# Down product before the next gate and up product in the expert pairs of a two-block model

## The diff under test

In `pairs_tensor` the down product of pair p-1 goes ahead of the gate and up product of pair p. In `pairs_vector` and `pairs_scalar` the copies of the down result move ahead of the product and the SiLU, and on ScalarE the issue of the next down weights goes with them.

```diff
         for pr in range(first, last):
             p, quad, odd = pr - first, pr // 2, pr % 2
             q = quad - quads[0]
+            if p:
+                self.down(t, sem, first, pr - 1)
             t.wait_ge(*self.gather_copied(sem, 4 * q + 2))
             t.wait_ge(*self.gather_copied(sem, 4 * q + 3))
             if p >= 2:
                 t.wait_ge(sem["hid"], p - 1)
             self.up(t, sem, first, pr)
-            if p:
-                self.down(t, sem, first, pr - 1)
             t.wait_ge(sem["hid"], p + 1)
...
+            if p:
+                self.keep_y(v, sem, p - 1)
             v.wait_ge(sem["act"], p + 1)
             b = self.hid[p % 2][:, 0:DE]
             v.do.tensor_tensor(b, b, m.bank[p % 2][:, DE:2 * DE], ALU.mult).then_inc(sem["hid"], 1)
             if not odd and quad + 1 < quads[1]:
                 self.choose(v, sem, quad + 1, quads[0])
-            if p:
-                self.keep_y(v, sem, p - 1)
...
+            if p:
+                self.keep_y_scalar(a, sem, p - 1)
+            if p and not first:
+                for block in range(2 * p + 2, min(2 * p + 4, EXPERTS)):
+                    self.load_down(a, block)
             a.wait_ge(sem["up"], 2 * p + 2)
             if p >= 2:
                 a.wait_ge(sem["low"], 2 * p - 2)
             a.do.activation(self.hid[p % 2][:, 0:DE], m.bank[p % 2][:, 0:DE], ACT.Silu).then_inc(sem["act"], 1)
-            if p:
-                self.keep_y_scalar(a, sem, p - 1)
             a.wait_ge(sem["hid_turned"], p + 1)
             a.do.activation(self.hid[p % 2][:, DE:2 * DE], m.bank[2][:, 0:DE], ACT.Copy).then_inc(sem["hid_ready"], 1)
-            if p and not first:
-                for block in range(2 * p + 2, min(2 * p + 4, EXPERTS)):
-                    self.load_down(a, block)
```

## What the kernel has to compute

```python
def expert_block(args):
    tok, e = args
    xb = h_pad[tok]
    hid = jax.nn.silu(xb @ w_gate[e]) * (xb @ w_up[e])
    return hid @ w_down[e]
...
out = (out.reshape(p_rows, d_).astype(jnp.float32) * buf_gate[:, None]).astype(h.dtype)
y = jnp.zeros((n + 1, d_), h.dtype).at[buf_tok].add(out)[:n]
```

## Baseline

| what | value |
|---|---|
| median of 3 runs | 1945.57 us (1943.18 to 1958.16) |
| the profiled execution, its own time | 1955.35 us |
| its span in the profile | 1953.4 us |
| TensorE matmuls busy | 1652.9 us (85%) |
| VectorE, ScalarE, GpSimd busy | 875.5, 559.3, 168.6 us |
| gate and up matmuls (line 2198) | 768 and 256, 605 and 595 ns each |
| down matmuls (line 2216) | 512, 592 ns each, 116.0 us busy in all |
| gather matmuls (line 2147) | 512 and 512, 288 and 282 ns each |
| HBM read | 305.17 MB |

### One profiled run, no edit

One profiled execution on the slowest core, in us unless ns is written; L12 is line 12 of the kernel. 1 busy time (PEld: TensorE's weight loads), 2 busy tenths in 40 slices (PEclk: granted clock), 3 DMA queues, 4 the chain that ended last, 5 costly groups with the idle time before them and its releaser, 6 DMA issues.

```text
span 1953.4 us, 22515 instructions
## 1 busy us (share of the span) xinstructions
PE 1652.9 (85%) x9465; PEld 1143.2 (59%) x9465; DVE 875.5 (45%) x1298; ACT 559.3 (29%) x955; POOL 168.6 (9%) x156
## 2 busy tenths in 40 slices
PE   4979888999999978888886777758789999999982
PEld 3756555888888846556655556546445545555541
DVE  5652644554355337685767556652621111111112
ACT  2212643443244223374544223221211111111110
POOL 0005000110011003000003212200000000000000
PEclk8978789999999989999987788879799999999996
DMA  9363011213521418101200000004159999999985
GB/s 375 147 263 123 1 44 43 87 52 94 167 65 52 155 42 162 44 1 45 87 0 1 1 2 2 1 1 195 69 212 409 420 420 417 418 406 416 412 366 194
DMA packets 120153, 312.99 MB, mean 160 GB/s; under 512 B 25712, under 2 KB 73840, under 8 KB 92272
## 3 DMA queue, kind: packets, MB, share of 16 engines
q1 hardware_dynamic: 101424, 235.33, 32.6%
q10 hardware_dynamic: 14016, 71.96, 9.0%
q0 software_dynamic: 4608, 4.21, 0.6%
HBM read 305.17 MB, written 18.87 MB: 166 GB/s over the span
## 4 chain that ended last, share of the span: by engine, by line
PE 59%; DVE 17%; DMA 12%; ACT 7%; issue 4%; SPq 1%; ACTq 1%; POOL 0%; DVEq 0%; POOLq 0%
PE bank L146 9%; PE bank L147 9%; PE bank L148 9%; PE bank L2198 9%; DMA weight_ring<-w_up_dram 8%; PE bank L2147 3%; PE bank L2216 3%; DVE dn_conv L1462 2%; PE bank L425 2%; PE bank L1611 1%; DMA expert_up<-w_up_dram 1%; PE bank L796 1%; DVE w_lo L350 1%; PE bank L767 1%; DVE dn_c L1748 1%
## 5 line engine op out<-in xcount | busy, mean ns | idle before, releaser
L2198 PE MATMUL bank<-weight_ring,residual_T 128*64 128x512 f32 x768 | 230.1, 605 | 23.0 <-DMA weight_ring<-w_up_dram 15.2
L2198 PEld LDWEIGHTS bank<-weight_ring,residual_T 128*64 128x64 f32 x768 | 76.3, 139 | 149.7 <-issue 147.5
L2430 DVE TENSOR_TENSOR hidden<-hidden,bank 128x256 f32<-128x256 f32 x32 | 13.5, 421 | 300.5 <-ACT hidden L2493 300.5
L146 PE MATMUL bank<-mlp_hT_hi,w_mlp_hi 128*128 128x512 f32 x352 | 138.4, 393 | 9.7 <-DVE mlp_hT_lo L456 9.7
L350 DVE TENSOR_TENSOR w_mlp_lo<-weight_ring,w_mlp_hi 128x1024 fp32r<-128x1024 f32 (+1 forms) x60 | 79.8, 1332 | 133.5 <-ACT w_mlp_hi L343 133.5
L147 PE MATMUL bank<-mlp_hT_lo,w_mlp_hi 128*128 128x512 f32 x352 | 137.6, 391 | 0.0
L148 PE MATMUL bank<-mlp_hT_hi,w_mlp_lo 128*128 128x512 f32 x352 | 137.4, 390 | 0.0
L146 PE MATMUL bank<-hT_hi,w_hi 128*128 128x512 f32 (+2 forms) x272 | 117.1, 430 | 21.0 <-DVE hT_lo L454 8.4
L350 DVE TENSOR_TENSOR w_lo<-weight_ring,w_hi 128x1024 fp32r<-128x1024 f32 x60 | 75.9, 1274 | 110.0 <-ACT w_hi L343 110.0
L2216 PE MATMUL bank<-expert_down,hidden 128*64 128x512 f32 x512 | 116.0, 592 | 0.5 <-ACT hidden L2497 0.5
L2198 PE MATMUL bank<-expert_up,residual_T 128*64 128x512 f32 x256 | 113.3, 595 | 0.0
(11 more groups left out here) (415 smaller groups left out, 3281.5 us busy)
## 6 DMA issues: line engine op xcount, KB each, us to landing
expert_down<-w_down_dram ACTq DMA_DIRECT2D x64, 1024.0 KB, 12.9
weight_ring<-w_gate_dram SPq DMA_DIRECT2D x48, 1024.0 KB, 8.5
weight_ring<-w_up_dram SPq DMA_DIRECT2D x48, 1024.0 KB, 18.0
weight_ring<-mod_w_dram SPq DMA_DIRECT2D x12, 2048.0 KB, 10.8
weight_ring<-w_in_dram SPq DMA_DIRECT2D x11, 2048.0 KB, 8.9
weight_ring<-ffn_up_dram SPq DMA_DIRECT2D x20, 1024.0 KB, 7.7
expert_up<-w_gate_dram SPq DMA_DIRECT2D x16, 1024.0 KB, 17.3
expert_up<-w_up_dram SPq DMA_DIRECT2D x16, 1024.0 KB, 21.9
```

Of the source, the lines that this page charges most:

```text
L146: t.do.matmul(out, lhs[0], rhs[0], start=first, stop=False)
L2198: last = t.do.matmul(bank[half * CAP:(half + 1) * CAP, :], src[:, k, at:at + CAP], sides[half][:, k], start=k == 0, stop=k == DC - 1)
```

## A guess before measuring

Bound by full DMA engines and nearly full TensorE: 30 rounds lose 7.3 us, about 2.5 return at the end, so some 5 us, giving 1960 or 1951 by where 9.8 us lay; 1957 us taken, range 1946 to 1970.

## On the chip

Slower: a run takes 2.2% more time than it did.

The changed kernel takes 1989.62 us (median of 4 runs, 1980.77 to 1994.29); the kernel before, run beside it, 1951.87 us (median of 4, 1943.18 to 1958.8). The ratio on record is 1.0222 with a 95% interval of 1.0185 to 1.026: slower by about 2.2%; the two medians alone give 1.0193, inside that interval. The profiled execution's span went from 1953.4 to 1987.0 us.

A forecast was written before the change was run, and what follows sets the result against it.

The forecast's parts named there:

- both TensorE and the DMA engines to be at their limit: In the pairs of experts: DMA engines full, TensorE busy 48.53 of 50 us; only lengthening TensorE's round beyond the weights' need counts.
- the transposes wait 1.0 us for the product: In each pair, TensorE has nothing between up and the transposes, so waits 1.0 us, as the first pair already did.
- the wait for the last gather copy: Between gather and next up: the down product now hides this wait, which made rounds 15.50 us against 14.74.
- A round is 14.74 + 1.0 = 15.74 us in every pair: Product to product in the pairs: 14.74 us without the copy wait, plus the new 1.0 us gap.
- the forecast sum: First product to the 31st: 30 rounds take 472.2 us against 464.9 before, 7.3 us more.
- the 2.5 us that were to come back at the end: At the stage's end: the last down but one (3.6 us) leaves the last up, a 1.0 gap replaces it.
- 5 us, as forecast: Whole kernel: 7.3 us more in the rounds, about 2.5 us back, so some 5 us on the profiled execution.
- two cases, 1960 and 1951: Median time: 1960 if the profiled execution's extra 9.8 us was weight waits in the pairs' stage, 1951 if elsewhere.
- its 9.8 us to the median: Whole kernel before: the median without the profile is 9.8 us lower than the profiled execution.
- The clock was taken as 1.00: TensorE in the pairs of experts: granted clock 1.00 in the profile before, with no term for a fall.

## Looking back

### Why the prediction was wrong

The main cause of the loss: TensorE now reaches the gather (its matmuls with the one-hot matrices) before VectorE has made these matrices, in every second pair. VectorE makes them right behind its product of SiLU and up half, as before; but the down product that used to run on TensorE meanwhile is no longer there. With only the four instructions that make them moved ahead of the wait for the SiLU, the changed kernel took 1948.54 us, a ratio of 1.0026 to the kernel before (0.9994 to 1.0058), in place of 1.0222. So about 2.0 of the 2.2% come from where they stand: 0.0196 of 1943.11 us, some 38 us.

That cost has two halves, read from the trace of the changed kernel. A round is the time from one product to the next. There are 15 rounds with late matrices. Each is 1.10 us longer than 15.75 for the wait alone: two of them, the first and the last, take 16.85 at full clock, 16.5 us in all. (The trace calls only 0.83 us of it idle; but the gather starts 1.34 us behind the start of the transposes, and 0.26 in a round without the wait.) In the 13 others the granted clock falls to 0.50 behind the pauses, and the gather takes 1.48 us more: 19.2 us. Together this is 35.7 us, which is the 35.8 us between the 508.3 us that 30 rounds took and the 472.5 us that they took with the matrices early.

Point by point:

- The prediction held both TensorE and the DMA engines to be at their limit, so that only what lengthens TensorE's round counts. This was right. With the matrices early and half of the gather moved ahead of the transposes, to fill TensorE's wait for the product, the kernel took 1942.2 us (0.9983, interval 0.9948 to 1.0017), and TensorE waited for weights again. No cost or gain of the order itself is left to see there.
- It had the transposes wait 1.0 us for the product in every pair: right, 0.97 us in 32 pairs.
- It had the down product hide the wait for the last gather copy: right. No such wait is left in the trace.
- "A round is 14.74 + 1.0 = 15.74 us in every pair": this step failed. It is 15.75 in every second pair and 18.33 in nearly all of the others. The sum moved the transposes next to the product and stopped there. It didn't ask what else had run behind the down product, and so put this second wait at nothing. What had run there were the one-hot matrices, 1.42 us of VectorE, which the diff leaves in place and the gather needs.
- With the matrices early the forecast sum is met: 472.5 us for 30 rounds against the 472.2 forecast. Of the 2.5 us that were to come back at the end, 1.2 did: 2.5 us less from the last product to the end (41.3 to 38.8), but the round before it took 12.46 in place of 11.15 us: its down product now stands right behind the transposes of the same pair, with no gather between, and waits 0.47 us for ScalarE's copy of the hidden rows. The measured ratio of 1.0026 is 5 us, as forecast, though its interval includes no change.
- The forecast of 1957 lay between two cases, 1960 and 1951, by where the profiled execution had lost its 9.8 us to the median. With the matrices early the stage has no weight waits left, and the median was 1948.54, near the lower case. The first product came anywhere from 1423.74 to 1436.05 us in the six profiled executions, so at least a part of such differences lies ahead of this stage.
- The clock was taken as 1.00 because it was 1.00 before; the sum had no term for it. In the changed kernel it fell in 13 rounds.

The wait could have been read ahead. The first pair of the kernel before, from which the 1.0 us came, had no down product in front, and shows the second wait too. TensorE's timeline of the kernel before:

```profile
1436.53 0.50 PE L2176 MATMUL bank<-constants,hidden 128*128 128x128 f32 x2 [0.97 <-DVE hidden L2430]
1437.87 0.74 PE L2147 MATMUL bank<-hot,h_rows_hi 128*128 128x256 f32 x4 [0.84 <-DVE hot L2342]
```

The prediction took the first of these two waits, 0.97 us, and not the second, 0.84 us, in the next row. The clock could not be read there: in that pair it stayed at 1.00, and the gather ran at full speed.

### What to carry to other kernels

Work that one engine does behind another's long operation is hidden by that operation, whether or not the diff names it: before moving the operation, list everything on the other engines that runs during it, and who reads it next. A first round that lacks the moved operation is a picture of the new order; read all of it, not one wait. And on a TensorE that is nearly full, give a pause two terms: its length, and a possible fall of the clock behind it, which here came behind some pauses and not behind others.

### What the runs showed of the hardware

The granted clock of TensorE fell from 1.00 to 0.50 after many, not all, pauses of about 2 us in a stretch that was otherwise full, and the price of a fall was about that of the wait itself: 1.3 to 1.5 us, in gather matmuls at 0.50. It fell in 13 of 15 cases behind pauses of 0.96 and 0.83 us with 0.51 us of transposes between them, in 13 of 15 behind one of 2.30 us, in 7 of 14 behind one of 1.69 us, and in none of the 30 rounds of the changed kernel with the matrices early, whose only pause was 0.97 us. In the changed kernel the first and the last of the 15 cases, with the same pauses as the others, kept it.

Length alone doesn't decide. Waits for weights, ahead of a gate and up product, left the clock at 1.00 at 2.33 us in the kernel before and at 2.14 and 3.25 us in the changed kernel with the matrices early and the gather split; in the kernel before it fell to 0.50 behind one of 5.08 us. The longest that left it, and the granted clock behind it (us; TensorE busy; granted clock, DMA share, GB/s):

```profile
1896.57 0.61 PE L2200 MATMUL bank<-weight_ring,residual_T 128*64 128x512 f32 x1 [3.25 <-DMA expert_up<-w_up_dram]
...
1896.50:1900.00 3.50, 3.43 (x16) 1.00 0.18 68
```

What decides between these outcomes, and between the two of the same 1.69 us pause, these runs don't show.
